# A layer norm whose second tile takes its row statistics on ScalarE instead of VectorE

**Profiler page.** One profiled execution on the slowest core, in us unless ns is written; L12 is line 12 of the kernel. 1 busy time (PEld: TensorE's weight loads), 2 busy tenths in 40 slices (PEclk: granted clock), 3 DMA queues, 4 the chain that ended last, 5 costly groups with the idle time before them and its releaser, 6 DMA issues.

```text
span 852.7 us, 10034 instructions
## 1 busy us (share of the span) xinstructions
PE 836.8 (98%) x4022; PEld 683.5 (80%) x4022; DVE 573.8 (67%) x731; ACT 427.0 (50%) x430; POOL 147.6 (17%) x132
## 2 busy tenths in 40 slices
PE   9999999999999999999999999999999999999996
PEld 6888888888888668888876988888888578888873
DVE  4532434356766689999997635415666699999987
ACT  4423232343531368888885231121313388888961
POOL 2400000002300113334323300000000222332213
PEclk9999999999999999999999999999999999999999
DMA  9993223111368399999979833230347599999874
GB/s 339 356 374 99 87 63 98 50 50 52 117 226 337 118 353 378 340 353 351 343 264 342 302 99 99 99 98 1 99 159 310 171 392 345 368 354 327 318 263 176
DMA packets 80693, 193.36 MB, mean 227 GB/s; under 512 B 8100, under 2 KB 8288, under 8 KB 80513
## 3 DMA queue, kind: packets, MB, share of 16 engines
q1 hardware_dynamic: 67488, 159.46, 52.0%
q0 software_dynamic: 13152, 33.19, 10.7%
HBM read 178.95 MB, written 29.38 MB: 244 GB/s over the span
## 4 chain that ended last, share of the span: by engine, by line
PE 89%; DVE 8%; ACT 1%; DMA 1%; issue 0%; SPq 0%; DVEq 0%; ACTq 0%
PE ps L516 61%; PE ps L930 10%; PE ps L871 3%; PE ps L697 2%; PE ps L682 2%; PE ps L899 1%; PE ps L579 1%; DVE xt_lo L1901 1%; DVE w_lo L1453 1%; PE ps L786 1%; DVE ps L1488 1%; DVE stats L1478 1%; PE ps L914 1%; PE ps L779 1%; DMA arena<-in_x_sample 1%; DVE arena L1495 1%
## 5 line engine op out<-in xcount | busy, mean ns | idle before, releaser
L1453 DVE TENSOR_TENSOR w_lo<-arena,w_hi 128x2048 fp32r<-128x2048 f32 x99 | 227.2, 2296 | 121.2 <-ACT w_hi L1129 119.8
L1129 ACT ACTIVATE w_hi<-arena 128x2048 fp32r<-128x2048 f32 x100 | 191.5, 1915 | 157.3 <-PE ps L516 149.8
L516 PE MATMUL ps<-w_hi,xt_hi 128*128 128x512 f32 x480 | 192.5, 401 | 0.0
L516 PE MATMUL ps<-w_hi,xt_lo 128*128 128x512 f32 x480 | 187.5, 391 | 0.0
L516 PE MATMUL ps<-w_lo,xt_hi 128*128 128x512 f32 x480 | 187.1, 390 | 0.0
L516 PE MATMUL ps<-xt_hi,w_hi 128*128 128x512 f32 (+1 forms) x304 | 116.5, 383 | 0.0
L516 PE MATMUL ps<-xt_hi,w_lo 128*128 128x512 f32 (+1 forms) x304 | 115.0, 378 | 0.0
L516 PE MATMUL ps<-xt_lo,w_hi 128*128 128x512 f32 (+1 forms) x304 | 114.9, 378 | 0.0
L516 PEld LDWEIGHTS ps<-w_hi,xt_lo 128*128 128x128 f32 x480 | 90.1, 188 | 19.3
L516 PEld LDWEIGHTS ps<-w_lo,xt_hi 128*128 128x128 f32 x480 | 90.3, 188 | 17.7
L516 PEld LDWEIGHTS ps<-w_hi,xt_hi 128*128 128x128 f32 x480 | 90.2, 188 | 17.5
(11 more groups left out here) (256 smaller groups left out, 1102.9 us busy)
## 6 DMA issues: line engine op xcount, KB each, us to landing
arena<-in_moe_w_gu SPq DMA_DIRECT2D x64, 1024.0 KB, 16.5
arena<-in_moe_w_down SPq DMA_DIRECT2D x32, 1024.0 KB, 17.5
arena<-in_mlstm_w_in SPq DMA_DIRECT2D x16, 1024.0 KB, 6.6
arena<-in_conv_w_in SPq DMA_DIRECT2D x12, 1024.0 KB, 10.5
expert_out<-ln_b POOLq DMA_DIRECT2D x8, 1024.0 KB, 13.7
arena<-expert_out SPq DMA_DIRECT2D x16, 512.0 KB, 7.1
arena<-in_mlstm_w_out SPq DMA_DIRECT2D x4, 1024.0 KB, 5.0
x_of_experts<-arena SPq DMA_DIRECT2D x8, 512.0 KB, 10.3
```

Source lines behind the costliest of these rows:

```text
L516: ins = pe.matmul(out, a, b, start=first and n == 0, stop=last and n == 2)
L1129: act.activation(w_hi[:, parity, :], raw(slot), ACT.Copy).then_inc(s_hi, 1)
L1453: dve.tensor_tensor(w_lo[:, parity, :], raw(slot), w_hi[:, parity, :].bitcast(F32), ALU.subtract).then_inc(s_lo, 1)
```

**Timings so far.**

| what | before |
|---|---|
| median of three runs | 854.56 us |
| runs | 854.13, 854.56, 855.66 us |
| profiled execution, first to last instruction | 852.7 us |
| TensorE busy | 836.8 us (98%) |
| VectorE busy | 573.8 us (67%) |
| ScalarE busy | 427.0 us (50%) |
| GpSimd busy | 147.6 us (17%) |
| mean granted TensorE clock | 0.998 |

**Reference program.**

```python
def _layer_norm(x, g, b):
    xf = x.astype(F32)
    mu = jnp.mean(xf, axis=-1, keepdims=True)
    var = jnp.mean(jnp.square(xf - mu), axis=-1, keepdims=True)
    y = (xf - mu) * lax.rsqrt(var + LN_EPS) * g.astype(F32) + b.astype(F32)
    return y.astype(x.dtype)

def _trunk(x, ...):
    for i in range(DEPTH):
        ...
        x = _layer_norm(ALPHA * x + mix, ln1_g[i], ln1_b[i])
        ffn = _grouped_moe(x, router_w, router_b, moe_w_gu[i], moe_w_down[i])
        x = _layer_norm(ALPHA * x + ffn, ln2_g[i], ln2_b[i])
    return x
```

**Change tried.** ScalarE gets a new function, `row_stats`, which takes the place of `root(1, 1)` and stands ahead of `last_residuals(0)`. It waits for both halves of tile 1's sum, copies the tile out of `ps` with its row sums accumulated, turns the sums into negative means, takes the squares of the centred tile with their row sums accumulated, and takes the square root. VectorE leaves out its two `bn_stats` and the `bn_aggr` of tile 1. Its subtraction waits for the squares, adds the negative mean, and writes into `z` instead of back into `ps`. The full-width outputs of ScalarE's two passes go into the residual buffer of tile 1, which nothing reads any more. Other tiles and other norms are as before.

```diff
--- before.py
+++ after.py
@@ -118,6 +118,7 @@
         mean_var = sb("mean_var", [P, NT, 2])
         std = sb("std", [P, NT])
         rstd = sb("rstd", [P, NT])
+        sums = sb("sums", [P, 3, NT])
         head_stats = sb("head_stats", [P, 8, 2, 6])
         head_mv = sb("head_mv", [P, 8, 2, 2])
         head_std = sb("head_std", [P, 8, 2])
@@ -261,6 +262,9 @@
         s_lnp = sem("norm_weights_loaded")
         s_stat = sem("norm_stats_ready")
         s_std = sem("norm_std_ready")
+        s_row = sem("norm_row_sums_ready")
+        s_neg = sem("norm_negative_mean_ready")
+        s_sq = sem("norm_row_squares_ready")
         s_sum = sem("mixer_tile_half_summed")
         s_nrow = sem("norm_rows_loaded")
         s_res = sem("residual_loaded")
@@ -1141,6 +1145,21 @@
                 act.wait_ge(s_stat, NT * call + t + 1)
                 act.activation(std[:, t:t + 1], mean_var[:, t, 1:2], ACT.Sqrt, bias=eps_ln[:, :]).then_inc(s_std, 1)
 
+            def row_stats(layer, t, n):
+
+                total = ps[:, 2 * t:2 * t + 2, :]
+                unread = x_back[:, t, :].rearrange("p (b n) -> p b n", b=2)
+                act.wait_ge(s_ysum, 2 * NT * layer + 2 * t + 2)
+                act.activation(unread, total, ACT.Copy, accum_out=sums[:, 0, t:t + 1]).then_inc(s_row, 1)
+                act.wait_ge(s_row, n)
+                act.activation(sums[:, 1, t:t + 1], sums[:, 0, t:t + 1], ACT.Copy, scale=-1.0 / D).then_inc(s_neg, 1)
+                act.wait_ge(s_neg, n)
+                act.activation(unread, total, ACT.Square, bias=sums[:, 1, t:t + 1], accum_out=sums[:, 2, t:t + 1]
+                               ).then_inc(s_sq, 1)
+                act.wait_ge(s_sq, n)
+                act.activation(std[:, t:t + 1], sums[:, 2, t:t + 1], ACT.Sqrt, scale=1.0 / D, bias=eps_ln[:, :]
+                               ).then_inc(s_std, 1)
+
             def mixer_norm(layer):
 
                 def evacuate(t, half):
@@ -1392,8 +1411,8 @@
             late_experts(0, experts(0))
             act.activation(warm[:, 0, 2:3], eps_ln[:, :], ACT.Sqrt)
             root(1, 0)
+            row_stats(0, 1, 1)
             last_residuals(0)
-            root(1, 1)
             halves_hi(3, (0,))
             unit_hi(SPLIT_CONV, 0, raw_count(2, 0), 0)
             halves_hi(3, (1,))
@@ -1472,7 +1491,13 @@
                 def total(t):
                     return ps[:, 2 * t:2 * t + 2, :]
 
+                def on_scalar(t):
+                    return call == 1 and t == 1
+
                 def stat(t):
+                    if on_scalar(t):
+                        dve.engine_nop().then_inc(s_stat, 1)
+                        return
                     for hf in range(2):
                         dve.wait_ge(s_ysum, 2 * NT * layer + 2 * t + hf + 1)
                         step_done(dve.bn_stats(stats[:, t, hf, :], total(t)[:, hf, :]))
@@ -1482,17 +1507,22 @@
 
                 def scale_and_shift(t):
 
+                    shifted = halves(z[:, t, :]) if on_scalar(t) else total(t)
                     if t == 0:
                         dve.wait_ge(s_lnp, 16 + 32 * (call + 1))
-                    dve.wait_ge(s_stat, NT * call + t + 1)
-                    step_done(dve.scalar_tensor_tensor(out=total(t), in0=total(t),
-                                                       scalar=mean_var[:, t, 0:1], in1=halves(ln_g[:, :]),
-                                                       op0=ALU.subtract, op1=ALU.mult))
+                    if on_scalar(t):
+                        dve.wait_ge(s_sq, t)
+                        step_done(dve.scalar_tensor_tensor(out=shifted, in0=total(t), scalar=sums[:, 1, t:t + 1],
+                                                           in1=halves(ln_g[:, :]), op0=ALU.add, op1=ALU.mult))
+                    else:
+                        dve.wait_ge(s_stat, NT * call + t + 1)
+                        step_done(dve.scalar_tensor_tensor(out=total(t), in0=total(t), scalar=mean_var[:, t, 0:1],
+                                                           in1=halves(ln_g[:, :]), op0=ALU.subtract, op1=ALU.mult))
                     dve.wait_ge(s_std, NT * call + t + 1)
                     do(dve.reciprocal(rstd[:, t:t + 1], std[:, t:t + 1]))
                     parts = (slice(0, 1), slice(1, 2)) if call == 3 and t == NT - 1 else (slice(0, 2),)
                     for part in parts:
-                        dve.scalar_tensor_tensor(out=halves(z[:, t, :])[:, part], in0=total(t)[:, part],
+                        dve.scalar_tensor_tensor(out=halves(z[:, t, :])[:, part], in0=shifted[:, part],
                                                  scalar=rstd[:, t:t + 1], in1=halves(ln_b[:, :])[:, part],
                                                  op0=ALU.mult, op1=ALU.add
                                                  ).then_inc(s_xr if t < NT - 1 else s_xr3, 1)
```

**After the run.** About level: a run takes 0.47% more time than it did.

The changed kernel takes 858.07 us, the median of six runs (857.61 to 861.37), against 854.35 us for the kernel before in the same comparison. The ratio is 1.0047, 95% interval 1.0035 to 1.0059: slower, by 3.7 us as the difference of the medians and by about 4.0 us as the ratio has it. Run again beside a later experiment, the same kernel took 857.58 us against 854.36, ratio 1.0031, interval 1.0020 to 1.0043.

What follows compares the result with a forecast made beforehand. The prediction took TensorE, busy 98% of the span, as the bound. A 3.3 us later third sum, less 1.0 returned, plus 0.2 for the split, gave 2.5 us on 854.56: 857.1 us, range 855.8 to 858.9.

Steps and rivals of the forecast that it cites:

- The step that TensorE would wait for the third residual: In the norm, ScalarE's copy of the third tile's residual comes at about 467.3, so that tile's sum starts 3.3 us late.
- ScalarE's chain: Second tile's two passes and small steps on ScalarE, 3.1 us from 463.12, then the third tile's residual, 1.01 us.
- The steps on what comes back: The fourth tile's sum regains its 0.96 us wait; products behind the norm lose 0.2 us to the second tile's later split.
- the norm's term: Net delay of the products behind the norm: 3.3 - 1.0 + 0.2 = 2.5 us, not paid back later.
- The step that VectorE is delayed too: In the norm, VectorE idles about 2.6 us until the squares are there and ends the second tile's norm later than before.
- The fall of the clock: A granted clock falling in TensorE's longer idle time would make the kernel slower still; no size given.

**Why the prediction was right in its direction and its range, and what it sized wrongly.**

**The main cause is that TensorE waited for a residual that ScalarE copied only after the new statistics.** ScalarE's four steps for the second tile stand ahead of its copy of the third tile's residual, and they can't begin until the second tile is summed. The copy ended at 468.07 us of the span instead of 461.54, and TensorE, which had nothing else in order, waited 2.84 us for it. A wait of 0.96 us ahead of the fourth tile's sum went away in return, because that tile's residual, which VectorE copies, was by then in place. From the last product of the second tile's sum to the first product behind the norm it was 24.09 us instead of 22.22: 1.87 longer. With the same passes run on a buffer that nothing reads and VectorE's statistics left as before, TensorE waited 2.97 us, and that stretch came to 24.04 us once the 1.63 us of a fallen clock are taken off; so the loss doesn't need VectorE to be late.

Position and length both count. With only the second tile's square root put ahead of the copy, and no passes on ScalarE, the stretch was 0.66 us longer than before. With the passes kept but the copy put first, it was still 1.26 longer, as TensorE then waited 0.95 and 1.25 us for VectorE, which waits for the squares. So putting the copy first gives back only 0.61 of the 1.87 us, and that kernel stays slower than the one before: 856.9 us, ratio 1.0025 (1.0013 to 1.0036).

**A second cause is the granted clock.** Behind the longer wait TensorE's granted clock fell from full speed to its lower level (1.2 GHz) in some executions. In a second profile of the changed kernel it was 0.86 and then 0.57 in two stretches of 3 us around and behind a wait of 3.04 us, and it took 6.09 us from the third tile's sum to the fourth's instead of 4.46: 1.63 us. With throwaway products in the wait the clock stayed at 1.00, the stretch was 24.09 us as in the change's profile without a fall, and the median went from 857.58 to 856.43 us; 9 of those 12 runs lie below the fastest of the eight of the change beside them. The Trainium skill, "TensorE: Matmul & The Clock Gate", Part 1 (the HAM clock gate), says that an idle TensorE is at 1.2 GHz, and that how many products of one kernel run at the lower clock differs from run to run. The traces agree, with 0.998 as the mean clock of one profiled execution of the changed kernel and 0.996 of another.

The two together fit the medians: 1.87 + 1.63 = 3.5 us for an execution with a fall lies between the medians' 3.2 and 3.7 us over the kernel before, and 10 of the change's 14 runs have a mean clock of 0.996 or less, where none of the 52 of the kernel before has. With the wait filled the median is 2.07 us over the kernel before, near the 1.87 of the norm.

**The step that TensorE would wait for the third residual** was right. The third tile's sum was forecast to start 3.3 us late. In the profile after, everything ahead of the norm already ran 1.09 us late, because an input tile landed late at the start; taken off, the sum started 468.12 - 463.97 - 1.09 = 3.06 us late. ScalarE's chain took 3.83 us from the first pass to the end of the copy (464.24 to 468.07) where 4.1 was reckoned: successive steps overlap a little, and the scaling step took 0.20 us instead of 0.29.

**The steps on what comes back** were off by a few tenths. 1.0 us was to return at the fourth tile's sum; 1.19 did (the delay fell from 3.06 to 472.58 - 469.62 - 1.09 = 1.87). It is more than the 0.96 us of the wait because the fourth sum now follows the transposes ahead of it without a break. 0.2 us was added for the split of the second tile into its rounded part and the remainder, and none of it appeared: the first convolution products started 474.50 - 471.55 - 1.09 = 1.86 us late. So the norm's term was 1.9 us, not 2.5.

**The step that VectorE is delayed too** was right in size (idle 2.72 us, 2.6 reckoned), but it doesn't set the time here. It does once the copy of the residual is put first.

**The fall of the clock** was named as a possible extra and had no term in the sum. That the total, 858.07 us against 857.1 forecast, came as near as it did is partly luck: the norm was put 0.6 us too high, and the clock, 1.63 us where a fall was profiled, was left out.

**What stays open.** The norm's 1.87 us is seen in the changed kernel's one profile without a fall and in the one with the wait filled. The clock's share over many executions is the difference of two medians, 1.15 us, and no sharper, and the change's four runs with a mean clock of 0.997 or more (857.06 to 857.86 us) are no faster than the rest; the one of them that was profiled had the late input. How late the input lands at the start differs from one execution to the next (0.49 us of wait in the profile before, 2.24 after), and of the runs without a profile it isn't known. Declaring the new tile and semaphores alone cost nothing (854.35 us, ratio 0.9995).

**What to carry to other kernels.**

Before work is moved to an engine that looks idle, look for what stands behind it in that engine's order and who waits for it: here 2.9 us of statistics, which could not begin before the second tile was summed, went ahead of a 1.0 us copy that TensorE needed next. Putting that copy first would not have saved the change, so compare also how long the work takes on the two engines: two passes with their small steps on ScalarE (2.9 us) replaced 1.5 us on VectorE. A new wait of TensorE may cost the granted clock as well. It fell here behind waits of 2.97 and 3.04 us and not behind one of 2.84, so read the clock behind each new gap, in more than one execution.

**What the runs showed of the hardware that was not expected.**

- An accumulating pass on ScalarE is two entries in the trace: the pass (1.03 us for the copy, 1.11 for the square of 1024 columns) and a read of the accumulator of 0.19 us that follows it.
- The fall of the clock behind nearly the same gap comes and goes: not behind a wait of 2.84 us in one profile of the changed kernel, but behind 3.04 in another, and behind 2.97 in a kernel whose two passes on ScalarE nothing reads. It cost 1.63 us each time, and by 471 us of the span the clock was back at 1.00.
- The kernel with the passes kept and the residual's copy put first showed a mean clock of 0.995 or 0.996 in 3 of its 12 runs, though its profile has no wait over 1.25 us in the norm; what happened in those runs was not profiled.
